# Giving out the scan's fill by weight in a one-core RWKV-7 / Hyena / MoE step

## The chip, the core and the metric

The kernel runs on one core of a Trainium2 chip. The metric is the device time of one execution in microseconds (us); lower is better. TensorE (PE) does matrix products, VectorE (DVE) and ScalarE (ACT) the elementwise work, GpSimd (POOL) a few elementwise steps of the scan, and SyncE (SP) issues the transfers of the weights.

## The reference, cut to what matters

Two groups of 128 tokens (context and latent) pass two layers with shared weights. In each layer one product `h @ w_in` gives the inputs of a RWKV-7 branch and of a Hyena branch. The RWKV-7 branch is a recurrence over 128 tokens, in both directions, for 8 heads:

```
def step(s, inp):
    r_t, w_t, k_t, v_t, kk_t, a_t = inp
    sa = jnp.einsum('bhvk,bhk->bhv', s, -kk_t)
    s = (s * w_t[:, :, None, :] + sa[..., :, None] * (kk_t * a_t)[..., None, :]
         + v_t[..., :, None] * k_t[..., None, :])
    return s, jnp.einsum('bhvk,bhk->bhv', s, r_t)
```

Beside it, each layer needs its modulation, `jax.nn.silu(cond) @ w_ada[l] + b_ada[l]`, 6144 columns wide. After the branches come a merge, an output product, two layer norms, and a dense feed-forward part (layer 0) or 8 experts with the best two of each token (layer 1).

## The kernel before, in words

**The scan.** The recurrence is computed in closed form over all 128 tokens, with no loop over them. A layer has 8 blocks `b`, two heads by two directions' worth of work each (`blk = b // 2`, direction `b % 2`). A block has `STEPS` = 18 steps, and each is a short group of matmuls whose result the next step needs after VectorE, ScalarE or GpSimd have worked on it:

- step 0: running sums of the decays (L966, L969). ScalarE then makes a tanh and two exponentials (L1540 to L1542), VectorE four factors (L1932 to L1936), and GpSimd the scaled keys (`keys_of`, L738 to L753).
- steps 1 and 2: the scores of the context group and of the latent group (`gram_pair`, L956); VectorE copies each under a mask (L1955). Step 1 waits for the last factor of step 0 (`BK`, L1936).
- steps 3 to 10: right-hand sides, then seven levels of a triangular inverse (L1003, L1006), with VectorE (`YS`, L1920) and ScalarE (`FM`, L1551) between the levels.
- steps 11 to 15: solve and refine (L1019, L1024). Steps 16 and 17: outputs and final states.

A new block starts every `HALF` = 9 steps, so two blocks run side by side, one in steps 0 to 8 and one in steps 9 to 17. The time in which each takes one step is called a clock here; a step of one block in a clock is a slot. There are 8 x 18 = 144 slots in a layer.

**The fill.** Between the slots `schedule` puts work that does not depend on the scan, so that TensorE has something to do while a step's result is on the other engines. A piece is an eighth of one 1024x256 tile of `w_in` (`part`, six matmuls at L843 to L845; tiles 8 to 18, so 88 pieces a layer) or one tile of `w_ada` (`ada`, L880; 24 pieces beside scan 0, 16 beside scan 1). That makes 112 pieces in layer 0 and 104 in layer 1. Pieces are spread evenly over the slots: after a slot, pieces are issued until `used` reaches `slot * len(fill) // slots`.

**What hangs on a piece.** The weights are float32 and every tile is split into a high and a low half before use: ScalarE copies (`WH`, L1435), VectorE subtracts (`WL`, L1770). During the scan this goes by quarters (`split`), and the quarters of the next tile are due one slot behind pieces 4 to 7 of this tile. Behind piece 7 comes `mix`: ScalarE (L1497) and, for tiles below 14, VectorE (L1871) take the tile's result out of PSUM bank 0. The first piece of the next tile waits for both. These items stand in the order of the slots on ScalarE's and VectorE's own queues as well, behind and ahead of the scan's items there. SyncE loads tiles in order into a ring of three (`WRING`); a load waits until the tile three places before has been used. GpSimd has none of the fill.

Of the kernel before, what the change touches and what calls it, by code (L numbers as in the profile page):

```python
# [60 lines left out]
STEPS = OUTPUT + 2  # L61

CLOCK_OF = list(range(STEPS))
HALF = (CLOCK_OF[-1] + 1) // 2

FILL_TO = 19


ROWS = [("mu0", RB), ("cw0", HB), ("mu1", RB), ("cw2", HB), ("cw1", HB), ("cb", HB), ("a0", 8), ("kk", 4), ("ka", 4),
# [55 lines left out]
def group_of(l, j):  # L125

    return next(g for g, (m, first, end) in enumerate(ADA_GROUPS) if m == l and first <= j < end)


def group_tiles(g):  # L130

    l, first, end = ADA_GROUPS[g]
    return [(l, j) for j in range(first, end)]


def wide(e):

    return e < WIDE
# [7 lines left out]
def schedule():  # L146

    sched = [("cond",)]
    for j in range(ADA_HEAD):
        sched.append(("ada", 0, j))  # L150
        sched += [("row", 0, j)] if j else [("row", 0, j), ("bias",)]
    sched += [("line", 0), ("consts",), ("turn", 0), ("params", 0), ("col", 0), ("barrier",)]

    def norm(l, w, turned):

        items = [("gates", l, w), ("resid", l, w, 0), ("z", l, w, 0), ("resid", l, w, 1), ("z", l, w, 1)]
        if turned:
            items += [("ht", *turned, 0), ("ht", *turned, 1), ("ht_done", *turned)]
        return items + [("affine", l, w)]

    sched += [("ht", 0, 0, 0), ("ht", 0, 0, 1), ("ht_done", 0, 0)]
    for l in range(LAYERS):

        sched += [("in", l, i) for i in range(5)] + [("keys", l), ("in", l, 5), ("key_norms", l), ("in", l, 6)]
        sched += [("values", l), ("in", l, 7), ("wprep", l), ("barrier",)]


        fill, pieces = [], 8
        behind = [(m, j) for g in ((1, 2), (3,))[l] for m, j in group_tiles(g)]
        gaps = ([2] * 10 + [4], [2, 1, 2, 1, 2, 1, 2, 1, 2, 1, 1])[l]  # L170
        for i in range(8, FILL_TO):
            after = {p: [] for p in range(pieces)}
            after[7].append((1, ("mix", l, i)))
            if i + 1 < FILL_TO:
                for q in range(4):
                    after[4 + q].append((1, ("split", l, i + 1, q)))
            fill += [(("part", l, i, p, pieces), after[p]) for p in range(pieces)]
            for m, j in [behind.pop(0) for _ in range(gaps[i - 8])]:
                g = group_of(m, j)
                ends = [(1, ("line", g)), (4, ("turn", g)), (7, ("col", g))] if j + 1 == ADA_GROUPS[g][2] else []  # L180
                fill.append((("ada", m, j), ends))
        fill[-1][1].extend((2 + q, ("split", l, FILL_TO + q // 4, q % 4)) for q in range(8))
        slots, slot, used, pending = 8 * STEPS, 0, 0, []

        def needed(piece, item):

            if piece[0] == "part":
                return piece[3] == 0 and item[0] == "split"
            g = group_of(piece[1], piece[2])
            return item[0] in ("line", "turn", "col") and item[1] < g  # L190

        for clock in range(HALF * 9):
            for b in range(8):
                if clock - b * HALF not in CLOCK_OF:
                    continue
                sched.append(("scan", l, b, CLOCK_OF.index(clock - b * HALF)))
                slot += 1
                sched += [item for due, item in pending if due <= slot]
                pending = [(due, item) for due, item in pending if due > slot]
                while slot * len(fill) // slots > used:  # L200
                    piece, after = fill[used]
                    early = [item for due, item in pending if needed(piece, item)]
                    sched += early
                    pending = [entry for entry in pending if entry[1] not in early]
                    sched.append(piece)
                    pending = sorted(pending + [(slot + delay, item) for delay, item in after], key=lambda entry: entry[0])
                    used += 1
        sched += [item for due, item in pending]

        rest = [[("part", l, i, 0, 1), ("later", l, i)] for i in range(FILL_TO, 22)]  # L210
        sched += [("barrier",), ("sine", l, 0), ("gn", l, 0), rest[0][0], ("sine", l, 1), rest[0][1], ("gn", l, 1),
                  ("filter", l, 0), rest[1][0], ("filter", l, 1), ("gn", l, 2), rest[1][1],
                  ("turn_z", l), ("filter", l, 2), ("gn", l, 3), ("filter", l, 3)]
        sched += [("conv", l, 0), ("conv", l, 1)]
        sched += [("merge", l, 0), ("merge", l, 1), ("o", l)] + norm(l, 0, (l, 1))
        sched += [("params", l + 1)] if l + 1 < LAYERS else []
        if l % 2 == 0:
            sched += [("pair", l, i, 0) for i in range(11)] + [("down", l, 0)]
        else:
            sched += [("router", l)]  # L220
            for q, e in enumerate(ORDER):
                before = ORDER[q - 1] if q else 0
                after = ORDER[q + 1] if q + 1 < NE else 0
                if wide(e):
                    for i in range(6):
                        sched.append(("pair", l, i, e))
                        if q == 0:
                            sched.append(("prep", l, i))
                        elif i == 0 and not wide(before):
                            sched.append(("scatter", before))  # L230
                    for i in range(6):
                        sched.append(("xdown", l, i, e))
                        if i in (2, 4) and not wide(after):
                            sched.append(("gather", after, i // 2 - 1))
                    continue
                extra = {m: [] for m in range(18)}
                extra[1] += [("silu", e, 0)] + ([] if wide(before) else [("scatter", before)])
                extra[3].append(("hid", e, 0))
                extra[5].append(("silu", e, 1))
                extra[7].append(("hid", e, 1))  # L240
                extra[9] += [("silu", e, 2), ("turnh", e, 0)]
                extra[10].append(("turnh", e, 1))
                extra[11].append(("hid", e, 2))
                extra[12].append(("turnh", e, 2))
                if not wide(after):
                    extra[14].append(("gather", after, 0))
                    extra[16].append(("gather", after, 1))
                extra[17].append(("scaled", e))
                for m in range(18):
                    sched += [("stile", l, m, e)] + extra[m]  # L250
        sched += norm(l, 1, (l + 1, 0) if l + 1 < LAYERS else None)
    sched.append(("barrier",))
    tiles = []
    for what, *a in sched:
        if what in ("in", "ada") or what == "part" and a[2] == 0:
            tiles.append(("ada" if what == "ada" else "in", a[0], a[1], 0))
        elif what == "conv" and a[1] == 0:
            tiles.append(("in", a[0], 21, 0))
        elif what == "merge":
            tiles += [("pa", a[0], a[1], 0), ("pb", a[0], a[1], 0)]  # L260
        elif what == "o":
            tiles += [("o", a[0], i, 0) for i in range(4)]
        elif what == "pair":
            tiles += [("gate", *a), ("up", *a)]
        elif what == "down":
            tiles += [("down", a[0], i, a[1]) for i in range(11)]
        elif what == "xdown":
            tiles.append(("down", *a))
        elif what == "stile":
            l, m, e = a  # L270
            tiles.append((("sg", "su")[m // 2 % 2], l, m // 4 * 2 + m % 2, e) if m < 12 else ("sd", l, m - 12, e))
    return sched, tiles
# [33 lines left out]
def build(nc, A, y_prompt, y_sample, new_state):  # L306
    ctx = ExitStack()
    with ctx:
# [81 lines left out]
        KS = RW[:, 4:8, :]  # L390
        LANE, LANES = 6400, 11776 + 2 * (FILL_TO - 14) * TOK

# [89 lines left out]


        sched, tiles = schedule()
        NT = len(tiles)
        number = {t: n for n, t in enumerate(tiles)}
# [75 lines left out]
        def in_scan(kind, i):  # L562

            return kind == "in" and 8 <= i < FILL_TO

# [1818 lines left out]
```

How the kernel before makes its waits and increments, by code:

```python
    def wait(self):  # L298
        if self.count:
            self.engine.wait_ge(self.own, self.count)
        for other, value in self.also:
            self.engine.wait_ge(other, value)
        self.also = []
# [318 lines left out]
        def slot_free(engine, n, half):  # L622
            old = slot_before(n)
            if old in small_no and half == 0:
                engine.wait_ge(ev("half_done"), small_no[old] + 1)
            else:
                engine.wait_ge(tile_done, old + 1)
# [45 lines left out]
        @block.sync  # L674
        def _(sp):
            for n in range(NT):
                if n >= RING:
                    old = n - RING
                    if split(old):
                        sp.wait_ge(lo_ready, 4 * split_no[old] + 4)
                    else:
                        sp.wait_ge(tile_done, old + 1)
                if n == moe_first:
                    sp.wait_ge(ev("route_dve"), 3)
                if moe(n) and (n == moe_first or tiles[n][3] != tiles[n - 1][3]):
                    expert = sp.value_load(IDS[0:1, tiles[n][3]:tiles[n][3] + 1], min_val=0, max_val=NE - 1)
                sp.dma_start(tile_view(WRING, n % RING, n), tile_source(n, expert if moe(n) else None))\
                    .then_inc(ring_in[n % RING], 16)
            for g, y in enumerate((y_prompt, y_sample)):
                sp.wait_ge(ev("affine"), 4 * (LAYERS - 1) + 2 + g + 1)
                sp.dma_start(y[0], X[:, g, :]).then_inc(y_out, 16)
            sp.wait_ge(y_out, 32)
            for x in range(2):
```

## Time and profile before

| what | value |
|---|---|
| median of 3 runs | 1968.43 us (1948.68 to 1977.29) |
| the profiled execution | 1966.69 us |
| its span, first to last instruction | 1964.9 us |
| mean granted TensorE clock over the span | 0.902 |
| TensorE matmul busy | 1687.3 us, 86% of the span |
| VectorE / ScalarE / GpSimd busy | 1128.2 / 765.9 / 128.2 us |

The span leaves out 1.8 us of the execution. Busy shares are means over stages with different limits. A granted clock of 1.0 is 2.4 GHz and 0.5 is 1.2 GHz. Scan 0 runs from about 138 to 408 us of the span, scan 1 from about 846 to 1165 us.

### The profile page before, as it was taken

To read this page: it belongs to the slowest core of one execution; us is meant where nothing else is said; L and a number is where in the kernel's file an instruction comes from. 1 tells how busy PE (TensorE), PEld (TensorE's weight loads), DVE (VectorE), ACT (ScalarE), POOL (GpSimd) and SP (SyncE) were. 2 spreads that over 40 slices of the span, in tenths; PEclk is the share of its full clock that TensorE was granted. 3 is DMA by queue.
4 is the path that set the end of the run, shared out by engine and by line. 5 is a ranking of instruction groups with operands and counts; after the bars stand their busy time and mean duration, and the time that the engine had idled before them with its cause. 6 is when DMAs were issued, how large, how long until landed. Compare 5 with 4: busy or idle time off the path is not lost.

```text
span 1964.9 us, 27932 instructions
## 1 busy us (share of the span) xinstructions
PE 1687.3 (86%) x11176; PEld 1470.9 (75%) x11176; DVE 1128.2 (57%) x1608; ACT 765.9 (39%) x1084; POOL 128.2 (7%) x177
## 2 busy tenths in 40 slices
PE   3779898976979996879898988777999989989896
PEld 1757787864869986858777776666989777878795
DVE  0655665548565546745444547664545577877654
ACT  0333333342344433432222233333434466766542
POOL 3010101002200000020001002000000000000000
PEclk9969999989979997978876869976999999999998
DMA  9422454451545553403332332215555688998751
GB/s 319 129 72 71 145 169 135 131 172 44 163 132 176 193 187 98 139 4 107 107 108 66 108 103 71 70 50 163 159 177 174 217 280 300 311 304 291 261 171 55
DMA packets 217376, 301.21 MB, mean 153 GB/s; under 512 B 8443, under 2 KB 172896, under 8 KB 217120
## 3 DMA queue, kind: packets, MB, share of 16 engines
q1 hardware_dynamic: 210032, 286.28, 45.1%
q0 software_dynamic: 4240, 11.42, 1.9%
q8 instruction: 89, 1.46, 0.3%
q10 hardware_dynamic: 2976, 1.73, 0.3%
q14 instruction: 39, 0.32, 0.1%
HBM read 297.83 MB, written 1.57 MB: 152 GB/s over the span
## 4 chain that ended last, share of the span: by engine, by line
PE 62%; DVE 13%; ACT 5%; DMA 5%; issue 3%; ACTq 0%; SPq 0%; DVEq 0%
PE PS L843 9%; PE PS L845 8%; PE PS L844 8%; DVE WL L1761 4%; PE PS L1178 3%; DMA WRING<-in_exp_w_in 3%; PE PS L1180 3%; PE PS L1179 3%; PE PS L1003 2%; PE PS L956 2%; PE PS L1006 2%; ACT WH L1424 2%; PE PS L1024 2%; PE PS L1333 1%; DMA WRING<-in_exp_w_out 1%
## 5 line engine op out<-in xcount | busy, mean ns | idle before, releaser
L1761 DVE TENSOR_TENSOR WL<-WRING,WH 128x1024 fp32r<-128x1024 f32 (+2 forms) x426 | 476.7, 1157 | 362.4 <-ACT WH L1424 358.6
L1424 ACT ACTIVATE WH<-WRING 128x1024 fp32r<-128x1024 f32 (+2 forms) x426 | 409.1, 1000 | 559.9 <-PE PS L845 289.6
L843 PE MATMUL PS<-HTH,WH 128*128 128x256 f32 x1568 | 475.3, 303 | 24.2 <-DVE HTL L1841 9.0
L844 PE MATMUL PS<-HTL,WH 128*128 128x256 f32 x1568 | 456.8, 291 | 0.0
L845 PE MATMUL PS<-HTH,WL 128*128 128x256 f32 x1568 | 456.6, 291 | 0.0
L843 PEld LDWEIGHTS PS<-HTH,WH 128*128 128x128 f32 x1568 | 311.5, 199 | 41.4 <-issue 27.7
L844 PEld LDWEIGHTS PS<-HTL,WH 128*128 128x128 f32 x1568 | 312.7, 199 | 1.3 <-issue 0.5
L845 PEld LDWEIGHTS PS<-HTH,WL 128*128 128x128 f32 x1568 | 311.4, 199 | 0.0
L1920 DVE TENSOR_TENSOR YS<-PS,LEVEL 128x512 fp32r<-128x512 f32 x112 | 77.3, 690 | 71.1 <-PE PS L1003 68.4
L1551 ACT ACTIVATE FM<-PS 128x512 fp32r<-128x512 f32 x96 | 57.4, 598 | 155.7 <-PE PS L1006 155.6
L1333 PE MATMUL PS<-WH,XGH 128*128 128x512 f32 (+1 forms) x240 | 90.8, 378 | 6.1 <-DVE WL L1761 6.0
L1770 DVE TENSOR_TENSOR WL<-WRING,WH 128x512 fp32r<-128x512 f32 x96 | 65.1, 688 | 52.7 <-ACT WH L1435 52.3
L956 PE MATMUL PS<-AR,BK 64*128 64x256 f32 x256 | 50.6, 529 | 45.6 <-DVE BK L1936 44.3
L1335 PE MATMUL PS<-WH,XGL 128*128 128x512 f32 (+1 forms) x240 | 89.3, 372 | 0.0
L1334 PE MATMUL PS<-WL,XGH 128*128 128x512 f32 (+1 forms) x240 | 89.2, 372 | 0.0
L1178 PE MATMUL PS<-WH,AH 128*128 128x512 f32 x220 | 86.7, 394 | 1.8 <-DVE WL L1761 1.8
L1180 PE MATMUL PS<-WL,AH 128*128 128x512 f32 x220 | 86.4, 393 | 0.0
L1179 PE MATMUL PS<-WH,AL 128*128 128x512 f32 x220 | 86.1, 392 | 0.0
L880 PE MATMUL PS<-WRING,CONDP 128*32 128x256 f32 x768 | 62.9, 454 | 17.9 <-DMA WRING<-in_w_ada 17.6
L1006 PE MATMUL PS<-FM,YS 128*128 128x128 f32 x448 | 74.4, 292 | 0.9 <-ACT FM L1551 0.8
L956 PEld LDWEIGHTS PS<-AR,BK 64*128 64x128 f32 x256 | 29.3, 247 | 56.7 <-DVE BK L1936 49.5
L1003 PE MATMUL PS<-YS,FM 128*128 128x128 f32 x384 | 62.4, 288 | 8.9 <-DVE YS L1920 7.1
(392 smaller groups left out, 2707.2 us busy)
## 6 DMA issues: line engine op xcount, KB each, us to landing
WRING<-in_exp_w_in SPq DMA_DIRECT2D x70, 1024.0 KB, 5.4
WRING<-in_w_ada SPq DMA_DIRECT2D x48, 1024.0 KB, 5.5
WRING<-in_w_in SPq DMA_DIRECT2D x42, 1024.0 KB, 5.8
WRING<-in_exp_w_out SPq DMA_DIRECT2D x40, 1024.0 KB, 5.1
WRING<-in_ffn_w_in SPq DMA_DIRECT2D x22, 1024.0 KB, 5.2
WRING<-in_exp_w_in SPq DMA_DIRECT2D x20, 768.0 KB, 4.6
WRING<-in_ffn_w_out SPq DMA_DIRECT2D x11, 1024.0 KB, 4.9
WRING<-in_w_o SPq DMA_DIRECT2D x8, 1024.0 KB, 4.9
```

What stands on the lines that cost most here:

```text
L843: mm(out, h[:, kb, c], hi[:, kb, :], start=kb == 0, stop=False)
L844: mm(out, h[:, kb, c], lo[:, kb, :], start=False, stop=False)
L845: last = mm(out, s[:, kb, c], hi[:, kb, :], start=False, stop=kb == k - 1)
L956: last = mm(PS[:, banks[hh], m * 256:(m + 1) * 256], BK[x][r, m, g, :], ar, start=True, stop=True)
L1003: last = mm(four(bk[1], s), FM[x][:, s, :], y[:, s, :], start=False, stop=True, skip_group_check=True)
L1006: last = mm(four(bk[0], s), y[:, s, :], FM[x][:, s, :], start=False, stop=True, skip_group_check=True)
L1178: mm(out, hi[:, kb0[1], t], h[:, j, w_], start=f, stop=False, skip_group_check=True)
L1179: mm(out, lo[:, kb0[1], t], h[:, j, w_], start=False, stop=False, skip_group_check=True)
L1180: last = mm(out, hi[:, kb0[1], t], s[:, j, w_], start=False, stop=e_, skip_group_check=True)
L1333: mm(out, hi, wh, start=first, stop=False)
L1424: fn(half_view(WH, m % 2, n, half), half_view(WRING, n % RING, n, half), ACT.Copy).then_inc(hi_ready, 2)
L1761: tt(half_view(WL, m % 2, n, half), half_view(WRING, n % RING, n, half), half_view(WH, m % 2, n, half).bitcast(F32), ALU.subtract).then_in ...
```

## The change

The shares of the fill are weighted by step. A slot of a block's step 0 counts four shares, one of step 1 or step 2 two, every other slot one. A layer then has 8 x (4 + 2 + 2 + 15) = 184 shares, and pieces are issued until `used` reaches `given * len(fill) // slots`, where `given` counts the shares so far. The due times of `split`, `mix`, `line`, `turn` and `col` are still counted in slots. The order of the pieces, the order of the tiles and every instruction stay as they are; where the pieces stand between the scan's steps moves.

```
+ROOM = {0: 4, 1: 2, 2: 2}
...
-        slots, slot, used, pending = 8 * STEPS, 0, 0, []
+        room = [ROOM.get(step, 1) for step in range(STEPS)]
+        slots, slot, used, pending, given = 8 * sum(room), 0, 0, [], 0
...
                 slot += 1
+                given += room[CLOCK_OF.index(clock - b * HALF)]
                 sched += [item for due, item in pending if due <= slot]
                 pending = [(due, item) for due, item in pending if due > slot]
-                while slot * len(fill) // slots > used:
+                while given * len(fill) // slots > used:
```

## Rows read from the trace of the kernel before

**Rows 1.** The page: TensorE's busy time, and its granted clock in 40 slices
```profile
PE 1687.3 (86%) x11176; PEld 1470.9 (75%) x11176; DVE 1128.2 (57%) x1608; ACT 765.9 (39%) x1084; POOL 128.2 (7%) x177
...
PEclk9969999989979997978876869976999999999998
```

**Rows 2.** TensorE's waits, whole span: us in total, times, longest
```profile
PE PS L956 <- DVE BK L1936: 44.3, 16, 4.9
```

**Rows 3.** TensorE's waits in scan 1, 846 to 1165 us
```profile
PE PS L956 <- DVE BK L1936: 24.1, 8, 4.9
PE PS L1003 <- DVE YS L1920: 6.3, 4, 3.4
PE PS L843 <- DVE WL L1770: 5.2, 3, 2.0
```

**Rows 4.** Windows, one block period each: busy us, granted clock, DMA
```profile
core 0: us, PE busy (x) PEld busy (x) DVE busy (x) ACT busy (x) POOL busy (x), PEclk, DMA share, GB/s
...
204.00:235.00 31.00, 28.20 (x253) 24.70 (x253) 19.52 (x36) 10.98 (x22) 3.96 (x5) 1.00 0.36 112
235.00:267.00 32.00, 30.22 (x273) 25.41 (x273) 21.94 (x43) 10.96 (x22) 3.45 (x5) 0.95 0.46 146
...
916.00:949.00 33.00, 29.28 (x251) 25.28 (x253) 19.52 (x36) 10.87 (x22) 4.21 (x6) 0.95 0.31 97
949.00:990.00 41.00, 35.52 (x251) 31.48 (x249) 20.99 (x40) 10.73 (x22) 3.68 (x6) 0.79 0.20 63
990.00:1034.00 44.00, 39.61 (x247) 35.12 (x246) 21.03 (x40) 9.70 (x20) 3.74 (x6) 0.69 0.35 112
1034.00:1079.00 45.00, 41.49 (x248) 35.63 (x245) 16.67 (x32) 13.55 (x24) 3.43 (x5) 0.66 0.23 71
1079.00:1117.00 38.00, 33.19 (x263) 27.36 (x265) 20.47 (x37) 12.00 (x24) 4.86 (x6) 0.87 0.34 109
```

**Rows 5.** Windows: the whole of scan 0 and of scan 1
```profile
137.70:408.50 270.80, 242.80 (x2108) 205.16 (x2108) 153.01 (x282) 89.14 (x174) 30.17 (x40) 0.94 0.39 124
846.00:1165.00 319.00, 279.50 (x1938) 241.95 (x1940) 153.15 (x279) 86.43 (x168) 30.87 (x40) 0.78 0.27 84
```

**Rows 6.** Timeline of TensorE, block 2 of scan 0, steps 0 and 1
```profile
start us, us, engine line op out<-in xcount [idle before <-releaser]
...
200.02 0.39 PE L843 MATMUL PS<-HTH,WH 128*128 128x256 f32 x1
...
200.84 0.56 PE L1006 MATMUL PS<-FM,YS 128*128 128x128 f32 x4
...
203.93 1.13 PE L956 MATMUL PS<-AR,BK 64*128 64x256 f32 x8 [1.76 <-DVE BK L1936]
```

**Rows 7.** The same stretch, timelines of ScalarE and VectorE
```profile
200.13 0.48 ACT L1540 ACTIVATE AA<-PS,A0H 128x256 f32<-128x256 f32 x1 [0.53 <-PE PS L969]
...
200.77 0.39 ACT L1542 ACTIVATE EI<-PS 128x258 f32<-128x258 f32 x1
...
201.27 0.43 DVE L1932 SCALAR_TENSOR_TENSOR T<-AA,KK 128x256 f32<-128x256 f32 x1 [2.01 <-ACT EI L1542]
...
203.38 0.50 DVE L1936 SCALAR_TENSOR_TENSOR BK<-T,EI 128x256 f32<-128x256 f32 x1
```

**Rows 8.** Window: steps 0 to 2 of block 2 of scan 0
```profile
198.80:208.90 10.10, 8.34 (x64) 6.89 (x63) 7.17 (x14) 2.26 (x6) 3.58 (x5) 1.00 0.64 204
```

**Rows 9.** Durations by line, min/median/max ns: a quarter's subtraction, its copy, a tile's mix
```profile
L1770 DVE TENSOR_TENSOR WL<-WRING,WH x96: 670/692/694, 162.9 to 1174.2; 128x512 fp32r<-128x512 f32 x96
...
L1435 ACT ACTIVATE WH<-WRING x96: 611/624/655, 162.2 to 1172.7; 128x512 fp32r<-128x512 f32 x96
...
L1871 DVE SCALAR_TENSOR_TENSOR HY<-PS,PT,HY x48: 465/474/483, 171.1 to 1023.1; 128x254 f32<-128x254 f32 x48
```

**Rows 10.** Scan 0's loads (us to landing), and ScalarE's wait for them
```profile
WRING<-in_w_in SPq DMA_DIRECT2D x12, 1024.0 KB, 9.2
```
```profile
ACT WH L1435 <- DMA WRING<-in_w_in: 11.0, 3, 5.6
```

**Rows 11.** Timeline, block 3 of scan 1: a tile's first piece waits behind VectorE
```profile
958.10 1.07 PE L880 MATMUL PS<-WRING,CONDP 128*32 128x256 f32 x16
...
961.78 0.36 PE L843 MATMUL PS<-HTH,WH 128*128 128x256 f32 x1 [2.04 <-DVE WL L1770]
```
```profile
959.30 1.78 DVE L1871 SCALAR_TENSOR_TENSOR HY<-PS,PT,HY 128x254 f32<-128x254 f32 x4 [0.61 <-ACT HY L1497]
```

## The prediction, made before the changed kernel ran

> **What bounds the kernel now.** I read the page first. TensorE is busy 86% of the span, and its granted clock dips in slices 19 to 24, which is scan 1 [rows 1]. A window over each scan puts sizes to that. Scan 0 takes 270.8 us at a mean clock of 0.94 with 2108 matmul records. Scan 1 takes 319.0 us at 0.78 with fewer records, 1938 [rows 5]. So scan 1 is longer although TensorE has less to do in it, and the reader should see that its clock, not its work, makes the difference. Next come TensorE's waits. The largest single entry of the whole span is step 1 of a block waiting for the last factor of step 0: 44.3 us over 16 times, one for each block of both scans, the longest 4.9 us [rows 2]. Scan 1 has 24.1 us of it [rows 3], so scan 0 has 20.2 us. Nothing else that TensorE waits for in scan 1 is over 6.3 us [rows 3].
>
> The timeline of one block shows why. Step 0's matmuls are followed by ScalarE from 200.13 to 201.16 us and VectorE from 201.27 to 203.88 us, and the first scores start at 203.93 us [rows 6, 7]. That chain is about 3.8 us long. TensorE has only two fill pieces and one half level to put beside it, so 1.76 us are idle [rows 6]. The change aims at this wait, and its ceiling is 44.3 us plus what the clock gives back.
>
> **The placement.** I walked the loop for both layers. A share gets 112/184 = 0.61 pieces in layer 0 (0.78 a slot before) and 104/184 = 0.57 in layer 1 (0.72 before). Between step 0 and step 1 of a block stand one share group of four and one slot of the older block. In block 0 of each scan nothing stood there and two pieces do now. In blocks 1 to 7 of scan 0 two pieces become three; in blocks 1 to 7 of scan 1 one piece becomes three. That is 2x2 + 7x1 + 7x2 = 25 pieces moved into the wait.
>
> **Cover gained.** A piece occupies TensorE 0.82 us from its first matmul to the next step's (200.02 to 200.84) [rows 6]; an `ada` piece runs 1.07 us [rows 11]. I take 0.82 for all. The waits have room: 4.9 us in the two block 0, (20.2 - 4.9)/7 = 2.2 us in scan 0 against 0.82, (24.1 - 4.9)/7 = 2.7 us in scan 1 against 1.64. What is saved is the time that these pieces took where they stood before, so 25 x 0.82 = **20.5 us** at most.
>
> **What it costs on VectorE and ScalarE.** With every tile move four quarter copies on ScalarE (0.62 us each), four subtractions on VectorE (0.69 us each) and, for tiles below 14, `mix` (1.78 us on VectorE) [rows 9, 11]: 4 x 0.69 + 1.78 = 4.54 us of VectorE a tile. In steps 0 to 2 VectorE already works 7.17 of 10.1 us [rows 8]. With a whole turnover of a tile in there it has 11.7 us, which is more than the old length of the stretch; TensorE's 8.34 us there become about 10.4 us with two and a half more pieces. By my walk eight of the 16 stretches get three or four quarters, and four get VectorE's `mix` (tiles 10 and 11 in both scans), three of these with all four quarters. Queued behind those items on VectorE are the masked copies of the scores, for which step 2, step 3 and ScalarE's `FM` wait, and the solve's residual. Ahead of the next tile's first piece stands the same queue: in scan 1 that piece waited 2.04 us behind `mix` [rows 11], and in block 3 `mix` moves to step 1, right behind the copies, where I expect over 4 us; in block 1 of scan 1 `mix` lands behind the four factors and ahead of that piece, about 3 us. One such wait goes: the level step in scan 1 that waited 3.4 us for `YS` behind a `mix` [rows 3] gets a slot more room. Bounds: nothing (VectorE has idle time in total, 153 of 271 us busy [rows 5]) to 20.4 us (ten stretches at 2.04). I take 6.5 us, nearer the low end, because only three stretches hold the whole turnover.
>
> **What the thinner steps lose.** Steps 3 to 17 drop from 1.56 to 1.22 pieces a clock (1.44 to 1.13 in layer 1). Two level steps and one piece still cover each other; I find no clock with two running blocks that is left with no piece. The lone ends do lose: nine clocks at the head and nine at the tail run one block, and there one more clock in each head and two in scan 0's tail go bare. The chain through `YS` or `FM` is then open by about 0.8 us each, an estimate from VectorE's 0.69 and ScalarE's 0.62 us for the same 128x512 shape [rows 9]. Four or five of those and some half-covered solve steps: 5 us, between 2 and 8.
>
> **The queues passed.** ScalarE's tanh and exponentials now find at most one `mix` or a quarter copy ahead of them that has run by then, because TensorE's step 0 itself lasts over a microsecond; priced at nothing, and at 0.62 us a block if that cover is gone. SyncE's loads follow the pieces. In scan 0 a `w_in` tile lands 9.2 us after its issue and ScalarE has already waited 11.0 us for three of them, the longest 5.6 us [rows 10], with nothing on TensorE to show for it. Three tiles (10, 14, 17) now have about 10 us between the piece that frees their place in the ring and their first quarter: nothing to 2 us of wait each, taken as nothing. GpSimd has no fill items, and its keys are done before VectorE's factors.
>
> Direct sum: 20.5 - 6.5 - 5 = **9 us** gained.
>
> **The clock.** In scan 1 four block periods in a row (949 to 1117 us) take 41, 44, 45 and 38 us at 0.79, 0.69, 0.66 and 0.87, while the one before takes 33 us at 0.95 [rows 4]. The period at 1034 us has 41.49 us of busy TensorE and two fewer vector items; only the clock is lower. The excess is 8 + 11 + 12 + 5 = 36 us. Each of these periods begins at a first-scores wait. With three pieces in place of one the wait shrinks and the stretch behind it is denser, so I expect fewer falls and earlier rises. Against it, the level steps are thinner, and a clock that has fallen may stay down through them. Bounds: 36 us back, to 12 us lost (one more period like the one at 1034 us). I take a third of the excess, **12 us**, since scan 0 with two pieces in the wait still dips (0.95 at 235 us [rows 4]).
>
> The Trainium skill (TensorE: Matmul & The Clock Gate, "Why this matters for your kernels") ties mid-kernel drops to long idle gaps between bursts of matmuls. Read strictly, waits of about 2 us would cost no clock and closing them would give none back. By that the sum would be the direct one alone; no single row here isolates the cause of a fall, so it is a rival below.
>
> **How the numbers follow.** The profiled execution took 1966.7 us, 1.7 us below the median of the three runs, so its own sum serves: 1966.7 - 9 - 12 = **1946 us**. The runs shown spread over 28 us, so about 2% (1929 and 2008 us) is what a measurement of this kernel can tell from no change.
>
> - Forecast, cover and a third of the clock: 1946 us, chance 0.45.
> - **Rival: the clock comes back whole.** Scan 1's periods run like the one at 916 us: 1966.7 - 9 - 36 = 1922 us. For it: the falls sit at the waits that are covered. Against: thin level steps. Chance 0.22.
> - **Rival: cover alone.** The falls move but do not get fewer: 1966.7 - 9 = 1958 us. Chance 0.20.
> - **Rival, slower: VectorE becomes late in steps 0 to 2.** The place is VectorE's queue between the factors and the masked copies. It decides from where VectorE's work in the stretch (7.17 us plus 0.69 a quarter and 1.78 a `mix`) exceeds TensorE's (about 10.4 us). Price: ten stretches at 2.04 us take back the cover, the thin ends cost 5, and one more period at the low clock costs 12: 1966.7 - 20.5 + 20.4 + 5 + 12 = 1984 us. For it: 11.7 against 10.4 us in three stretches. Against: the other thirteen have less. Chance 0.13.
>
> That the change does nothing is no rival: the walk shows the pieces move. The low end is full cover with no loss and most of the clock, 1966.7 - 20.5 - 35 = 1911 us; the high end is the slower rival, 1984 us. Faster than 1929 us takes most of the second case and the lucky edge of the first: 0.24. Above 2008 us only a worse form of the last: 0.03. The rest, 0.73, is within 2%.
>
> **What would show it.** TensorE's wait at the first scores should fall from 44.3 to about 22 us over 16 times, and the two long ones from 4.9 to about 2. If its waits for `WL` at L843 and for the masked copies grow past 10 us, the VectorE rival is at work. The window over scan 1 should show a mean clock above 0.78 and fewer than 319 us; if its clock stays or falls, the clock term was wrong. Scan 0 should lose 4 to 8 us. Outside the scans nothing should move by more than the clock does. The forecast would be wrong if falls of the clock hang on the thin level steps and not on the waits.

## The result, and the profile after

The change is faster: 1904.09 us median of four runs (1901.56 to 1914.12) against 1966.60 us of the kernel before (1948.68 to 1977.29), a ratio of 0.970 with an interval of 0.966 to 0.974. That lies below the predicted 1946 us and below the low end of the range, 1911 us. The profiled execution of the changed kernel took 1914.12 us, the longest of its four, against 1966.69 us before; what follows accounts for that difference of 52.6 us, not for the further 10 us of the medians.

The page of the changed kernel answers to [rows 1]:

```profile
PE 1648.5 (86%) x11176; PEld 1435.0 (75%) x11176; DVE 1126.7 (59%) x1608; ACT 765.9 (40%) x1084; POOL 129.1 (7%) x177
...
PEclk9979999989989998968999988959999999999998
```

The same 11176 matmuls are busy 38.8 us less, while VectorE, ScalarE and GpSimd change by 1.5 us or less. No work left TensorE, so its matmuls ran faster. The digits from slice 19 on no longer stay at 6 to 8.

TensorE's waits over the whole span, after (us in total, times, longest), answering to [rows 2]. Lines stand 4 further down than before:

```profile
PE PS L960 <- DVE BK L1940: 23.0, 15, 2.4
...
PE PS L847 <- DVE WL L1774: 10.4, 4, 3.8
PE PS L1007 <- ACT FM L1555: 9.3, 12, 0.8
...
PE PS L1007 <- DVE YS L1924: 4.7, 4, 1.9
```

Before, the last three stood at:

```profile
PE PS L1003 <- DVE YS L1920: 7.1, 6, 3.4
...
PE PS L843 <- DVE WL L1770: 5.6, 4, 2.0
...
PE PS L1003 <- ACT FM L1551: 1.6, 2, 0.8
```

The first-scores wait lost 21.3 us (44.3 [rows 2] to 23.0). Two waits took some of it back, 4.8 us behind `WL` and 7.7 us behind `FM`, and the one behind `YS` lost 2.4 us: 11.2 us fewer in all.

To put the rest into stages I bound each scan by its own first and last matmul (step 0 of block 0, states of block 7), since a fixed window as in [rows 5] would cut another part of the work. Before, then after; the columns are those of [rows 4]:

```profile
137.70:406.60 268.90, 241.73 (x2092) 204.74 (x2092) 153.01 (x282) 88.48 (x172) 30.17 (x40) 0.94 0.39 123
846.00:1167.20 321.20, 281.70 (x1964) 243.78 (x1964) 153.57 (x280) 86.81 (x169) 30.87 (x40) 0.78 0.26 83
```
```profile
138.10:404.20 266.10, 240.93 (x2096) 203.10 (x2100) 152.67 (x282) 88.28 (x172) 31.01 (x40) 0.95 0.40 128
839.40:1110.40 271.00, 241.42 (x1964) 208.60 (x1968) 151.85 (x280) 87.03 (x169) 30.93 (x40) 0.91 0.32 99
```

| stage | before, us | after, us | difference | of it TensorE busy | of it TensorE idle |
|---|---|---|---|---|---|
| ahead of scan 0 | 137.7 | 138.1 | +0.4 | | |
| scan 0 | 268.9 | 266.1 | -2.8 | -0.8 | -2.0 |
| between the scans | 439.4 | 435.2 | -4.2 | | |
| scan 1 | 321.2 | 271.0 | -50.2 | -40.3 | -9.9 |
| behind scan 1 | 797.7 | 801.9 | +4.2 | | |
| span | 1964.9 | 1912.3 | -52.6 | | |

So the whole gain is scan 1's. There 1964 matmul records took 281.70 us and the same 1964 take 241.42: 40.3 us of the 50.2 are the clock, which went from 0.78 to 0.91. Idle time fell by 11.9 us over both scans, which agrees with the 11.2 us of the list of waits.

Windows laid on the low stretches show where the clock was lost. Before, the six longest of scan 1, 111.5 us together:

```profile
849.00:857.00 8.00, 4.71 (x20) 3.48 (x22) 4.16 (x8) 0.91 (x3) 2.77 (x4) 0.50 0.01 2
905.80:918.90 13.10, 10.85 (x43) 8.85 (x44) 6.00 (x12) 1.62 (x4) 3.58 (x5) 0.50 0.41 135
964.00:977.00 13.00, 13.00 (x70) 12.44 (x70) 2.91 (x6) 1.79 (x4) 0.00 (x0) 0.50 0.23 72
991.00:1014.60 23.60, 23.47 (x112) 21.30 (x105) 9.10 (x19) 2.49 (x5) 0.00 (x0) 0.50 0.32 101
1035.50:1065.80 30.30, 30.30 (x162) 26.09 (x161) 10.66 (x20) 6.34 (x11) 0.00 (x0) 0.50 0.28 87
1141.20:1164.70 23.50, 22.13 (x108) 21.19 (x109) 5.31 (x11) 1.47 (x3) 0.00 (x0) 0.50 0.22 73
```

Granted 0.50 is 1.2 GHz. In the fifth of them TensorE is busy for all of 30.30 us and gets through 162 matmuls, 5.3 per us; at full clock it did 253 in 31 us, 8.2 per us [rows 4]. A full busy column is no sign of pace. What stood ahead of the falls is read from the timeline. For the second, the fourth, the fifth and the sixth:

```profile
906.65 1.12 PE L1003 MATMUL PS<-YS,FM 128*128 128x128 f32 x4 [3.36 <-DVE YS L1920]
...
989.49 1.13 PE L956 MATMUL PS<-AR,BK 64*128 64x256 f32 x8 [2.24 <-DVE BK L1936]
...
1033.69 1.14 PE L956 MATMUL PS<-AR,BK 64*128 64x256 f32 x8 [2.85 <-DVE BK L1936]
...
1140.97 0.49 PE L843 MATMUL PS<-HTH,WH 128*128 128x256 f32 x1 [1.76 <-DVE WL L1770]
```

The fourth and the fifth are first-scores waits: the clock drops about 1.5 us behind the end of each and stays down for 24 and 30 us. The first of the six begins inside such a wait, the one of 4.9 us in block 0. The other three, 49.6 us together, stand at other waits: for `YS`, and for `WL` at a tile's first piece (2.04 us at 961.78 [rows 11], and 1.76 us). So not all of scan 1's low clock stands at the wait that the change aims at.

After, the first-scores waits of blocks 1 to 7 of scan 1 end in at most 6.8 us of low clock. The scan begins in a low stretch that lasts until 853 us; the longest that begins within it is 10 us:

```profile
863.50:873.40 9.90, 9.12 (x46) 7.50 (x48) 2.51 (x5) 3.22 (x8) 0.50 (x1) 0.50 0.01 2
880.60:887.10 6.50, 6.50 (x30) 5.07 (x27) 1.99 (x4) 0.00 (x0) 0.00 (x0) 0.50 0.64 203
887.40:948.40 61.00, 53.00 (x479) 46.24 (x477) 40.41 (x77) 21.71 (x44) 7.85 (x10) 1.00 0.33 103
```

The last row is 61 us at the full clock, across the first scores of two blocks; before, [rows 4] show no block period of scan 1 above 0.95.

### The profile page after: what moved, and what is told of

Read it like the earlier page. It is cut to its first block, busy times and chain, and to the rows that moved or that the text cites. A ratio compares the mean times of both kernels' runs of the same rounds, so it can differ in the third digit from the quotient of the medians.

```text
span 1912.3 us, 27928 instructions
## 1 busy us (share of the span) xinstructions
PE 1648.5 (86%) x11176; PEld 1435.0 (75%) x11176; DVE 1126.7 (59%) x1608; ACT 765.9 (40%) x1084; POOL 129.1 (7%) x177
## 4 chain that ended last, share of the span: by engine, by line
PE 61%; DVE 13%; ACT 5%; DMA 5%; issue 4%; ACTq 0%; SPq 0%; DVEq 0%
PE PS L847 9%; PE PS L849 8%; PE PS L848 8%; DVE WL L1765 4%; DMA WRING<-in_exp_w_in 4%; PE PS L1182 3%; PE PS L1184 3%; PE PS L1183 3%; PE PS L1007 2%; PE PS L1010 2%; ACT WH L1428 2%; PE PS L960 2%; PE PS L1337 1%; PE PS L1338 1%; PE PS L1339 1%
## 5 line engine op out<-in xcount | busy, mean ns | idle before, releaser
L847 PE MATMUL PS<-HTH,WH 128*128 128x256 f32 x1568 | 467.5, 298 | 30.6 <-DVE WL L1774 10.4
L849 PE MATMUL PS<-HTH,WL 128*128 128x256 f32 x1568 | 450.9, 288 | 0.0
L848 PE MATMUL PS<-HTL,WH 128*128 128x256 f32 x1568 | 450.4, 287 | 0.0
L847 PEld LDWEIGHTS PS<-HTH,WH 128*128 128x128 f32 x1568 | 305.5, 195 | 53.0 <-issue 41.1
L848 PEld LDWEIGHTS PS<-HTL,WH 128*128 128x128 f32 x1568 | 306.4, 195 | 1.2 <-issue 0.5
L849 PEld LDWEIGHTS PS<-HTH,WL 128*128 128x128 f32 x1568 | 304.5, 194 | 0.0
L884 PE MATMUL PS<-WRING,CONDP 128*32 128x256 f32 x768 | 60.5, 441 | 17.8 <-DMA WRING<-in_w_ada 17.5
L1439 ACT ACTIVATE WH<-WRING 128x512 fp32r<-128x512 f32 x96 | 57.2, 628 | 34.8 <-DMA WRING<-in_w_in 33.4
L1010 PE MATMUL PS<-FM,YS 128*128 128x128 f32 x448 | 68.8, 276 | 0.0
L1007 PEld LDWEIGHTS PS<-YS,FM 128*128 128x128 f32 x384 | 51.4, 193 | 21.6 <-DVE YS L1924 17.3
```

The source lines that it names most:

```text
L847: mm(out, h[:, kb, c], hi[:, kb, :], start=kb == 0, stop=False)
L848: mm(out, h[:, kb, c], lo[:, kb, :], start=False, stop=False)
L849: last = mm(out, s[:, kb, c], hi[:, kb, :], start=False, stop=kb == k - 1)
L1007: last = mm(four(bk[1], s), FM[x][:, s, :], y[:, s, :], start=False, stop=True, skip_group_check=True)
```

## The experiments

The theory is that idle time of TensorE behind step 0 costs clock, and that the change gains by shortening it. The first rival is that the clock comes from the other places the pieces went or left (thinner level steps, denser steps 1 and 2). The second is that the gain is the cover alone. In the table, "wait" is the first-scores wait over both scans, and each scan is bounded by its own first and last matmul. The median of the kernel before beside these runs was 1966.17, 1964.93 and 1964.92 us on the three occasions. The expectations speak of "low clock": as the granted clock is 0.5 or 1.0, that is twice the missing share of the mean clock times the length, 2 x 0.22 x 321.2 = 141 us for scan 1 before. Waits, scans and clocks are read from one profiled execution of each kernel.

| kernel | median, us | ratio, interval | wait, us | scan 0: us, clock | scan 1: us, clock |
|---|---|---|---|---|---|
| before | 1966.60 | | 44.3 | 268.9, 0.94 | 321.2, 0.78 |
| the change | 1904.09 | 0.970, 0.966 to 0.974 | 23.0 | 266.1, 0.95 | 271.0, 0.91 |
| layer1_only | 1909.58 | 0.972, 0.967 to 0.976 | 31.3 | 269.1, 0.93 | 262.2, 0.95 |
| layer0_only | 1955.88 | 0.993, 0.989 to 0.998 | 36.0 | 267.4, 0.94 | 321.1, 0.78 |
| step0_only | 1903.72 | 0.970, 0.965 to 0.975 | 17.6 | 255.2, 0.97 | 272.6, 0.90 |
| idle_filled | 1923.38 | 0.980, 0.975 to 0.985 | 16.2 | 262.4, 0.97 | 282.4, 0.92 |
| steps12_only | 1941.98 | 0.989, 0.986 to 0.993 | 45.4 | 290.0, 0.89 | 273.0, 0.91 |
| longer_wait | 1931.87 | 0.982, 0.978 to 0.985 | 36.3 | 300.1, 0.85 | 277.6, 0.91 |
| step0_filled | 1901.13 | 0.968, 0.964 to 0.973 | 4.5 | 250.3, 1.00 | 274.2, 0.90 |
| step0_six | 1914.86 | 0.977, 0.971 to 0.982 | 9.6 | 278.4, 0.91 | 259.4, 0.95 |
| idle_seven | 1936.02 | 0.979, 0.971 to 0.987 | 27.6 | 262.3, 0.97 | 302.3, 0.83 |
| idle_behind | 1961.68 | 0.998, 0.994 to 1.001 | 44.3 | 275.8, 0.93 | 303.3, 0.85 |
| both_filled | 1884.67 | 0.959, 0.954 to 0.963 | 4.9 | 251.8, 0.99 | 257.0, 0.97 |

**One layer at a time.** The weights act in one layer, the other is spread evenly as before.

```
-        room = [ROOM.get(step, 1) for step in range(STEPS)]
+        room = [ROOM.get(step, 1) if l == 1 else 1 for step in range(STEPS)]   # layer1_only; l == 0: layer0_only
```

> The weights apply to scan 1 alone; scan 0 keeps the even spread. If the gain is TensorE's clock in scan 1 coming back: scan 1 takes about 271 us with about 50 us at the low clock, as with the whole change, scan 0 about 269 us, and the time is about 1915 us. If the gain is the cover of the waits in both scans: about half of the gain, near 1935 us.

> The weights apply to scan 0 alone. If the gain is the clock in scan 1: scan 1 stays near 321 us with about 140 us at the low clock, and the time is 1955 to 1963 us. If the gain is cover in both scans: near 1935 us.

Layer 1 alone gives 56.6 us, layer 0 alone 10.3 us; together 66.9 against 62.5 us for the change. The stages add up nearly as if each had its own price, and most of it is scan 1. In layer0_only scan 1 starts 5 us earlier and repeats the length (321.1 us) and the clock (0.78) of before. In layer1_only scan 1 is the same program as in the change and yet took 262.2 us at 0.95 against 271.0 at 0.91. So two profiles of one scan can differ by 9 us, and smaller differences between scans of the table need no cause of their own.

**Step 0 or steps 1 and 2.** The weights are split: `ROOM = {0: 4}` in step0_only, `ROOM = {1: 2, 2: 2}` in steps12_only.

> Four shares behind step 0 and one behind every other step: as much fill or a little more in the wait for the first scores, less behind steps 1 and 2. If filling that wait is what keeps the clock up: low clock in scan 1 at most 70 us, time 1900 to 1915 us. If the dense steps 1 and 2 are what brings a fallen clock back: low clock in scan 1 near 100 us, time near 1935 us.

> Two shares behind steps 1 and 2, one behind every other step, step 0 included: the wait for the first scores keeps its two pieces or one (45 us or a little more in all), the stretch behind it is denser. If the wait itself costs the clock: low clock in scan 1 stays at 120 us or more, time 1955 to 1975 us. If the dense stretch behind the wait brings the clock back: low clock in scan 1 near 90 us, time near 1935 us.

The weight on step 0 alone gives all of the change's gain. The two double shares add nothing that can be measured. By the walk, the change has three pieces between step 1 and step 3 of blocks 1 to 7, as many as the kernel before, and step0_only has two; so denser steps 1 and 2 are not the source.

steps12_only gains 23 us although its total wait is 1.1 us longer than before; neither expectation (120 us or more of low clock in scan 1 and 1955 us or more, or 90 us and 1935) was met. By the walk, its rounding puts two pieces in the wait of scan 1 where there was one, and one in that of scan 0 where there were two; between step 1 and step 3 stand four and five pieces where there were three. Scan 0 goes to 290.0 us at 0.89: with less in the wait it loses clock, although more stands behind it. Scan 1 goes to 273.0 us at 0.91 (in its fastest execution, 1929.04 us) while its first-scores waits fall only from 24.1 to 21.4 us. Whether the piece in the wait or the one behind it brought that back, this run does not tell.

**Useless work in the wait.** No piece is moved. Behind each step 0 the kernel before gets 14 matmuls (7 in idle_seven) into PSUM columns that nothing reads, so TensorE has more to do and no more comes of it.

```
+for z in range(14):
+    mm(PS[:, 1, 320:512], IDR[:, :], HTH[:, z % KB, 0:192], start=False, stop=True, skip_group_check=True)
```

> The kernel before, fill spread evenly, with 14 idle matmuls (128x192, into an unused part of a PSUM bank that nothing reads) behind each block's step 0. No useful work is moved. If the clock is lost to the idle stretch itself: low clock in scan 1 falls from about 140 us to 80 or less and the time to about 1935 us, although TensorE has more to do. If only useful work moved into the wait pays: the time stays at 1966 us or rises by up to 10 us.

> The kernel before with 7 idle matmuls behind each step 0 in place of 14, about as much as one more piece. If it takes only the step from one piece to two in scan 1's waits: low clock in scan 1 between 45 and 75 us and a time of 1925 to 1940 us. If the clock follows the idle time in proportion: half of what 14 gave, low clock near 95 us, about 1945 us.

Windows of both scans, idle_filled:

```profile
138.20:400.60 262.40, 248.63 (x2204) 214.14 (x2204) 152.62 (x282) 88.54 (x172) 30.19 (x40) 0.97 0.40 126
839.90:1122.30 282.40, 254.47 (x2076) 220.54 (x2080) 153.13 (x280) 86.78 (x169) 30.86 (x40) 0.92 0.30 95
```

Scan 1 holds 112 more matmuls than before and is 38.8 us shorter, its clock up from 0.78 to 0.92; the whole is 43 us faster. No more useful work stands in the wait than before, and nothing else moved, so cover can't be the reason: filling this wait brings the clock back, which is shown by this run more directly than by the change itself.

It also helps where the wait itself is untouched. Scan 1's waits for `WL` are as long as before (5.2 us in total), but the two that were followed by 13.0 and 23.5 us of low clock are now followed by none and by 3.2 us:

```profile
954.73 0.36 PE L843 MATMUL PS<-HTH,WH 128*128 128x256 f32 x1 [2.04 <-DVE WL L1772]
...
1104.08 0.45 PE L843 MATMUL PS<-HTH,WH 128*128 128x256 f32 x1 [1.76 <-DVE WL L1772]
```
```profile
953.00:999.00 46.00, 41.64 (x389) 37.15 (x389) 27.77 (x53) 15.21 (x31) 3.58 (x5) 1.00 0.37 117
1104.20:1107.40 3.20, 3.20 (x18) 2.86 (x19) 0.38 (x1) 0.27 (x1) 0.00 (x0) 0.50 1.09 364
```

So a fall does not depend on the one wait ahead of it alone.

With 7 matmuls the gain is 29 us and scan 1's clock is 0.83, between none (0.78) and 14 (0.92). I had also thought of a step, with one bare wait more or less deciding. The time lies in the range expected for that (1925 to 1940 us), the low clock, about 103 us, near the 95 us expected of a proportion; the run does not decide between them.

**The same work one step later.** idle_behind puts 7 such matmuls behind step 1 instead, where they leave the wait as it is.

> The kernel before with 7 idle matmuls behind each step 1, not behind step 0: the wait for the first scores stays as it is, the stretch behind it is denser, and TensorE has about 11 us more to do that nothing hides. If the wait alone decides: falls at the first scores as before, low clock in scan 1 above 110 us, 1966 to 1980 us. If a dense stretch behind the wait lets the clock rise again: no fall of over 14 us starts at the first scores, low clock in scan 1 below 80 us, about 1945 us.

The wait is 44.3 us again and the total is 0.998, no change. But scan 1 is shorter, 303.3 us at 0.85, and scan 0 longer, 275.8 us. The two first-scores waits that cost 24 and 30 us of low clock before now cost this:

```profile
997.90:1000.90 3.00, 3.00 (x14) 2.19 (x13) 2.92 (x8) 0.00 (x0) 0.74 (x1) 0.50 0.67 233
1001.30:1024.80 23.50, 22.09 (x213) 19.81 (x212) 14.11 (x27) 7.57 (x15) 0.00 (x0) 1.00 0.42 130
1032.00:1041.80 9.80, 8.60 (x37) 7.36 (x39) 3.98 (x8) 0.00 (x0) 1.79 (x3) 0.50 0.01 2
1042.20:1069.20 27.00, 23.72 (x217) 20.79 (x215) 13.03 (x24) 12.47 (x23) 2.50 (x4) 1.00 0.37 118
```

So falls still come at these waits, and they are shorter. Both expectations are met in part: low clock in scan 1 is about 91 us, and the time is level with before. In scan 1 these 7 matmuls, which leave the wait as it is, raise the clock as much as the 7 of idle_seven in the wait (0.85 and 303.3 us against 0.83 and 302.3 us). That it is the idle time of the wait as such which costs the clock is therefore not shown: more work for TensorE next to the wait does as well there. Scan 0 answers otherwise (0.93 against 0.97), and only in the wait does the extra work pay (1936 against 1962 us).

**A longer wait in the changed kernel.** One factor of step 0 (`AR`, L1937 after) is computed three times over, with the same result.

```
-steps(stt(AR[x][:, :, 0, :], ...))
+for _ in range(3):
+    steps(stt(AR[x][:, :, 0, :], ...)); steps.wait()
```

> The changed kernel, with one of VectorE's factors of step 0 computed three times over (the same values), so that the wait for the first scores is about 2.1 us longer in each of 16 blocks and all work stays where it was. If idle time there costs only itself: 16 x 2.1 = 33 us more, about 1937 us, and low clock in scan 1 still near 50 us. If it costs the clock as well: low clock in scan 1 above 110 us and 1955 to 1985 us.

The wait grew by 13.3 us, not by the 33 us expected, and the median by 27.8 us, so a microsecond of this wait costs about two on average (VectorE's 6 to 7 us more a scan are in that price). The profiled execution is the longest of its four, 1950.05 us. In it the two scans differ. In scan 1 the wait grew by 6.5 us (11.0 to 17.5) and the scan by 6.6 us, with the clock kept at 0.91: there the wait cost only itself. In scan 0 it grew by 6.8 us (12.0 to 18.8) and the scan by 34.0 us, with the clock down to 0.85. At the first scores of block 6 of scan 0 stands a single fall of 34 us:

```profile
345.60:379.40 33.80, 33.63 (x175) 28.95 (x177) 12.61 (x26) 6.97 (x12) 0.92 (x1) 0.50 0.22 71
```

So a given wait need not cost a fall, and where it does the length varies.

**More weight on step 0.** step0_six has `ROOM = {0: 6}`; step0_filled has `{0: 4}` and 10 useless matmuls behind step 0.

> Six shares behind step 0, one behind every other step: 3.7 and 3.4 pieces there in place of 2.7 and 2.5. If TensorE's cover still limits: wait for the first scores below 8 us and 1890 to 1900 us. If VectorE's queue or the thin steps take it back: waits for YS, FM and WL grow by as much as the other shrinks, and 1904 us or more.

> Four shares behind step 0 alone, and 10 idle matmuls behind each step 0 (about 1 us at full clock). If the clock is still lost in what is left of the waits: low clock in both scans falls below 50 us together, 1885 to 1898 us. If what is left of the waits does no harm: 1904 us, or up to 8 us more where the idle matmuls delay work.

With weight 6 (again 184 shares) the first-scores wait falls to 9.6 us, and yet nothing is won over the change: the median is 10.8 us above it, the profiled execution level with it (1911.63 against 1914.12 us). TensorE's waits of step0_six:

```profile
PE PS L847 <- DVE WL L1774: 17.1, 5, 4.4
...
PE PS L960 <- DVE BK L1940: 9.6, 12, 1.7
...
PE PS L990 <- DVE MAT L1959: 4.7, 5, 2.0
```

That is the VectorE rival of the prediction: the pieces bring their quarters and `mix` into steps 0 to 2, the next piece waits for `WL` and step 3 for the masked copies. It exists, and in scan 0 a weight of 6 is where it eats up the cover: scan 0's longest fall, 20 us in block 2, begins at step 3's wait for the copies, and scan 0 is 12.3 us longer than in the change. Scan 1, at 259.4 us and 0.95, is 11.6 us shorter. In step0_filled the useless matmuls bring no VectorE work along. Scan 0 then runs at 1.00, and its 250.3 us, 18.6 us under before, are all that a fully clocked scan 0 was worth. Its scan 1 stays at 0.90 although the first-scores wait is nearly gone; other waits are left there, above all 5.9 us for `WL`, which the next kernel fills. The median is level with the change's, between the two ranges expected.

**What the experiments pointed to.** both_filled takes weight 4 on step 0 in scan 0, the change's weights in scan 1, 10 useless matmuls behind every step 0, and 26 ahead of the first pieces of tiles 9 and 12 in scan 1, where TensorE waits for `WL` behind `mix`.

```
+if a[0] == 1 and a[2] == 0 and a[1] in (9, 12):   # first piece of tile 9 or 12, layer 1
+    for z in range(26): mm(...)                   # as above
```

> Scan 0 with four shares behind step 0 alone, scan 1 with the weights of the change, 10 idle matmuls behind every step 0, and 26 ahead of the first piece of tiles 9 and 12 of scan 1, where TensorE waits behind mix. If the low clock that is left in scan 1 hangs on those two waits: low clock there below 35 us and 1885 to 1896 us. If not: 1900 to 1908 us.

It is the fastest, 1884.67 us (1878.86 to 1890.40), 19 us below the change: scan 0 at 0.99, scan 1 at 0.97 and 257.0 us. In scan 1 the wait for `WL` at a tile's first piece fell from 7.2 us to 0.9. Which of the two fillings of scan 1 gave how much was not separated.

## Why the prediction was wrong

**The failed step is the clock term.** I took 12 us; the busy times of the two scans say 41 us (0.8 + 40.3). The step was "a third of the excess" of 36 us. Both factors were too small. By the mean clock, scan 1 was short of 0.22 x 321 = 71 us of full clock before and of 0.09 x 271 = 24 us after, an estimate: about two thirds came back, of twice the excess. The excess was counted in four block periods against one at 0.95. That left out what scan 1 lost elsewhere: 849 to 857, 906 to 919 and 1141 to 1165 us are all at 0.50 (the windows of before above). And the share came from scan 0, which "with two pieces in the wait still dips": 0.95 there was in truth a small loss, since step0_filled shows that a scan 0 without any fall is only 18.6 us shorter, idle time included. The sum with the measured terms is 41 clock + 12 idle, against 52.6 us.

**The rival "the clock comes back whole"** (1922 us, chance 0.22) was the mechanism, and even it stopped 8 us short of the profiled 1914.1 us, because its 36 us were the same undercount. Its condition, that falls sit at the covered waits, held for part of them: three of the six longest stood at other waits. Its clock did not come back whole either: 0.91, with 262.2 us possible in layer1_only and 257.0 in both_filled.

**The direct sum was right.** 9 us were forecast and 11.9 us of idle time went. Term by term: cover 20.5 forecast, 21.3 measured; VectorE's queue 6.5 forecast, 2.4 measured (`WL` +4.8, `YS` -2.4); thinner steps 5 forecast, 7.7 measured, as 0.8 us twelve times behind `FM` where there were two, the 0.8 us that the prediction took for a lone step. The two costs missed in opposite directions, so part of the agreement is luck. And seven of scan 1's ten `FM` waits stand outside the lone head, one to a block period. There the walk of the change leaves neither a piece nor another slot between step 8 of a block and its step 9; the prediction looked only for clocks without a piece and found none.

**The placement and the signs were right.** The first-scores wait was to fall to about 22 us and fell to 23.0; the two of 4.9 us in block 0 were to fall to about 2 and fell to 2.3 and 2.1. In block 3 of scan 1 the tile's first piece was to wait over 4 us behind `mix` and waited 3.8; in block 1, about 3 us, and it waited 3.4. VectorE's timeline of the changed kernel shows that queue:

```profile
875.55 0.83 DVE L1940 SCALAR_TENSOR_TENSOR BK<-T,EI 128x256 f32<-128x256 f32 x1
876.30 1.77 DVE L1875 SCALAR_TENSOR_TENSOR HY<-PS,PT,HY 128x254 f32<-128x254 f32 x4
877.99 0.68 DVE L1774 TENSOR_TENSOR WL<-WRING,WH 128x512 fp32r<-128x512 f32 x1
```

`BK` ends at 876.4, `mix` runs behind it, then the last quarter of the next tile, and only at 878.77 us can the piece begin. TensorE's timeline has it as:

```profile
878.77 0.36 PE L847 MATMUL PS<-HTH,WH 128*128 128x256 f32 x1 [3.40 <-DVE WL L1774]
```

Here a wait for the factors turned into a longer one for `WL`, and behind it the clock fell for 6.5 us (the window from 880.60 above). Scan 0 was to lose 4 to 8 us and lost 2.8: its waits for `WL` and `YS` grew, and it had little clock to win. The 3.4 us wait for `YS` did go. By one sign of the prediction, waits for `WL` and the masked copies past 10 us, the VectorE rival was at work: `WL` alone reached 10.4 us. It took 4.8 us, far from the price of that rival. The rival's turning point was also set too high: the stretch of steps 0 to 2 gets not two and a half more pieces but one in scan 0 and two in scan 1, since all 25 moved pieces stand between step 0 and step 1.

**The rule of the Trainium skill** (TensorE: Matmul & The Clock Gate, "Why this matters for your kernels") that I weighed, that drops come from long idle gaps, does not describe this kernel when read strictly. The waits of 2.24 and 2.85 us above were each followed by 24 to 30 us at 0.50, and filling such waits with useless work gave 43 us. The rival that rested on it, cover alone (1958 us), is refuted by idle_filled. Another section of that page of the Trainium skill ("A second HAM failure mode: psum-queue depth-cycling") says that frequent short idle times between groups of matmuls can make the clock swing between its levels and cost throughput; scan 1 before, with its waits of 4.9 us and less and a clock that goes between 0.50 and 1.00, agrees with that one, and I had not set it against the trace.

**What the prediction got right without proof** is that the falls hang on the waits more than on the thin level steps: idle_filled thins none. The thin steps did get thinner, and their `FM` waits of 0.8 us do seem to cost some clock: the 9.9 us at 863.50 in the changed kernel begin right behind two of them. That is read from one timeline and was not tested.

**Left open.** Why one wait is followed by a fall and another of the same length is not; in longer_wait the lengthened waits of scan 1 cost no clock. Nor is it shown why the kernel before had 0.94 in scan 0 and 0.78 in scan 1 with first-scores waits of nearly the same total, 20.2 and 24.1 us. Of the +4.2 us behind scan 1, 3.3 us are again TensorE being busy longer for the same 4102 matmuls (699.36 and 702.65 us); neither that nor the 4.2 us gained between the scans has a cause that was tested, nor do the 10 us by which the medians differ more than the profiled executions.

## What to carry to other kernels

When two stages do like work and one is slower, compare TensorE's busy time for equal matmul counts before pricing any wait: the difference in busy time is the clock, and here it was more than three times what I allowed for it. Idle time of the engine that sets the end can cost more than its own length (in longer_wait 28 us of median for 13 us of wait; in its profile about one for one in scan 1, five for one in scan 0), so a short wait repeated in each period is worth filling, even with work that nobody reads (idle_filled, both_filled). Moved useful work brings its helpers' work along on VectorE and ScalarE, and past some weight that only moves the wait (step0_six).

## What the runs showed of the hardware that I had not expected

- 14 matmuls (median 275 ns each) behind each step 0, of no use, made the kernel 43 us faster (1966.17 to 1923.38 us); together with the moved pieces, useless matmuls took it to 1884.67 us.
- A wait of 2.2 to 2.9 us was followed by 24 to 34 us at 1.2 GHz while TensorE was busy 99 to 100% of that time (23.47 of 23.60, 30.30 of 30.30, 33.63 of 33.80 us). Being busy all the time did not by itself bring the clock back. The length of the wait did not decide: waits of 3.49 and 3.62 us in scan 1 before (at 1079 and 1116 us) were followed by about 7 us each.
- The pattern of the clock can repeat from kernel to kernel: layer0_only's scan 1, the same order of work as before behind a scan 0 of other length, took 321.1 us against 321.2, both at 0.78. It need not: layer1_only's scan 1, the same as the change's, took 262.2 us against 271.0.
- A 0.96 us VectorE factor computed twice more lengthened the wait by only 0.9 us per block (13.3 us over 15 or 16), not by two factors. In one block of scan 0 the three computations took 2.27 us, and the factor behind them 0.42 us in place of 0.86.
